# Building the broadcast gate rows with TensorE instead of a round trip through DRAM

### Which function is being tuned?

```python
mod = (jax.nn.silu(c) @ w_mod + b_mod)[:, None, :]
sh_a, sc_a, gt_a, sh_f, sc_f, gt_f = jnp.split(mod, N_MOD, axis=-1)
h = rms_norm(x, g_mix) * (1.0 + sc_a) + sh_a
p = h @ w_in
...
mixed = jnp.concatenate([y_r, y_m], axis=-1).astype(x.dtype) @ w_out
x = x + gt_a * mixed
h2 = rms_norm(x, g_ffn) * (1.0 + sc_f) + sh_f
x = x + gt_f * moe(h2.reshape(B * T, D), w_router, b_router, w_up, b_up, w_down, b_down).reshape(B, T, D)
```

### Which lines change?

The three arrays are no longer loaded from DRAM. The four gate chunks are copied to `modr` like the other modulation chunks. After rg, TensorE makes gateF_p, gateF_s, gateA_p and gateA_s: the prompt's with one column of the identity, repeated over 128 columns, as the stationary matrix, the samples' with the selectors. Six more PSUM banks' worth of results pass through the ring, and ScalarE copies them out. gateA_p and gateA_s lie over `modr`, so ScalarE copies gateA_p only when the products of gateA_s are done. SyncE's stores, their wait, the loads, and the two waits for the loads are gone. Two semaphores more are reserved for each of two lists, and not used.

```diff
--- before.py
+++ after.py
@@ -227,7 +227,7 @@
         o += 2 * NSEQ * (HD + 1)
         QM = at(o, 2, NSEQ, 72); QMF = at(o, 2, 576); o += 1152
         vmask0 = at(o, 2, 4, HD); convrow = at(o, D); lgTm = at(o, NTOK); o += 1024
-        Cst = at(o, 2, H, HD + 1); gst = at(o, 4, 128); o += 2 * H * (HD + 1)
+        Cst = at(o, 2, H, HD + 1); o += 2 * H * (HD + 1)
         sT = at(o, H, 128); cbuf = at(o, KD, 27); o += 512
         tmpB = at(o, H, 128); o += 512
         km = at(o, NT, 512); o += 1536
@@ -263,8 +263,8 @@
                 sems[name] = ctx.enter_context(nc.semaphore(name))
             return sems[name]
 
-        loaded = [S(f"slot{c}_loaded") for c in range(4)]
-        used = [S(f"slot{c}_used") for c in range(4)]
+        loaded = [S(f"slot{c}_loaded") for c in range(6)]
+        used = [S(f"slot{c}_used") for c in range(6)]
         UP, DOWN = 8, 4
         PIECES = UP + DOWN
         piece_in = [S(f"piece{c}_in") for c in range(PIECES)]
@@ -315,7 +315,7 @@
         CH = (["mod0", "mod1", "mod2", "mod3", "mqk0", "mod4", "mqk1", "mod5", "rq", "mod10", "rk", "mod11",
                "mv", "rv", "rg", "mo", "mod6", "mod7", "mod8", "mod9", "out0", "out1"])
         NCH = len(CH)
-        USES = [len(range(c, NCH, 4)) for c in range(4)]
+        USES = [len(range(c, NCH, 4)) if c < 4 else 0 for c in range(6)]
 
         def chunk_source(name):
             if name.startswith("mod"):
@@ -343,12 +343,10 @@
                 if c == "rv":
                     OUTS += [f"rT{h}" for h in range(2 * H)]
                 if c == "rg":
-                    OUTS += ["gateA_s"]
+                    OUTS += ["gateF_p0", "gateF_p1", "gateF_s0", "gateF_s1", "gateA_p0", "gateA_p1", "gateA_s"]
         Q = {n: q for q, n in enumerate(OUTS)}
         NQ = len(OUTS)
         TURN_BANKS = (6, 7, 0, 1, 0, 1, 4, 5)
-        GATE_ROWS = {4: 0, 5: 1, 10: 2, 11: 3}
-        GATES_IN = 3
         GROUPS = [(0, 0), (1, 0), (0, 1), (1, 1), (0, 2), (1, 2)]
 
         def tok(t):
@@ -373,17 +371,6 @@
                     sp.wait_ge(S("projected"), Q["mod11"] + 1)
                     load_state(0)
                     load_state(1)
-                if n == 14:
-                    sp.wait_ge(S("evacuated"), Q["mod11"] + 1)
-                    sp.wait_ge(S("conv_done"), 1)
-                    sp.wait_ge(S("cbuf_ready"), 1)
-                    rows = a["gate_rows"].rearrange("r (n u c) -> r n u c", n=4, u=4)
-                    for u in range(4):
-                        sp.dma_start(rows[:, :, u, :], gst[32 * u:32 * u + 32]).then_inc(S("gates_out"), 16)
-                    sp.wait_ge(S("gates_out"), 16 * 4)
-                    sp.dma_start(gateF_p, a["gate_rows"][0:1, D:2 * D].to_broadcast([128, D])).then_inc(S("gates_in"), 16)
-                    sp.dma_start(gateA_p, a["gate_rows"][0:1, 0:D].to_broadcast([128, D])).then_inc(S("gates_in"), 16)
-                    sp.dma_start(gateF_s[0:64, :], a["gate_rows"][1:1 + NSEQ, D:2 * D].unsqueeze(1).to_broadcast([NSEQ, TS, D]))                        .then_inc(S("gates_in"), 16)
                 if n == 18:
                     sp.wait_ge(S("evacuated"), Q["rT7"] + 1)
                     sp.dma_start(brow_late[0:12, :], a["b_mod"][0].rearrange("(n c) -> n c", n=12)).then_inc(S("brow_late_in"), 16)
@@ -522,13 +509,32 @@
                 pe.wait_ge(S("sel_in"), 16)
                 pe.wait_ge(S("evacuated"), Q["mod11"] + 1)
 
+                def prompt(name, n):
+                    bank_free(Q[name])
+                    for u in range(4):
+                        last = pe.matmul(psum[:, Q[name] % BANKS, 128 * u:128 * u + 128],
+                                         ident[:, 32 * u:32 * u + 1].to_broadcast([128, 128]), modr[:, n, :],
+                                         start=True, stop=True)
+                    last.then_inc(S("projected"), 1)
+
+                prompt("gateF_p0", 10)
+                prompt("gateF_p1", 11)
+                for n in range(2):
+                    name = f"gateF_s{n}"
+                    bank_free(Q[name])
+                    for u in range(4):
+                        last = pe.matmul(psum[0:64, Q[name] % BANKS, 128 * u:128 * u + 128], selS[:, u, :],
+                                         modr[:, 10 + n, :], start=True, stop=True)
+                    last.then_inc(S("projected"), 1)
+                prompt("gateA_p0", 4)
+                prompt("gateA_p1", 5)
                 bank_free(Q["gateA_s"])
                 for n in range(2):
                     for u in range(4):
                         v = u // 2
                         c = 256 * n + 128 * (u % 2)
                         last = pe.matmul(psum[64 * v:64 * v + 64, Q["gateA_s"] % BANKS, c:c + 128], selS[:, u, :],
-                                         gst[:, n, :], start=True, stop=True)
+                                         modr[:, 4 + n, :], start=True, stop=True)
                 last.then_inc(S("projected"), 1)
 
             SPREADS = {("mv", 0): (0, 0), ("mv", 1): (0, 1), ("mv", 2): (1, 0), ("rv", 0): (1, 1),
@@ -1088,8 +1094,7 @@
             act.wait_ge(S("zeroed"), 1)
             evac("c", [(cT[:, :, 0:9], psum[:, 0, 0:256].rearrange("p (k c) -> p k c", k=KD)[:, :, 0:9])])
             def evac_mod(n):
-                dst = gst[:, GATE_ROWS[n], :] if n in GATE_ROWS else modr[:, n, :]
-                evac(f"mod{n}", [(dst, psum[:, bq(f"mod{n}"), 0:128])])
+                evac(f"mod{n}", [(modr[:, n, :], psum[:, bq(f"mod{n}"), 0:128])])
 
             def evac_modT(n):
                 src = psum[:, bq(f"modT{n}"), 0:128].rearrange("p (t c) -> p t c", t=4)[:, :, 0:9]
@@ -1202,6 +1207,13 @@
                         act.activation(v, v, ACT.Exp)
                     act.activation(cdec[:, 0, 0:4], cdec[:, 0, 0:4], ACT.Exp).then_inc(S("exps_done"), 1)
                 if name == "rg":
+                    for u in range(2):
+                        evac(f"gateF_p{u}", [(gateF_p[:, 512 * u:512 * u + 512], bank(Q[f"gateF_p{u}"]))])
+                    for u in range(2):
+                        evac(f"gateF_s{u}", [(gateF_s[0:64, 512 * u:512 * u + 512], bank(Q[f"gateF_s{u}"], 64))])
+                    act.wait_ge(S("projected"), Q["gateA_s"] + 1)
+                    for u in range(2):
+                        evac(f"gateA_p{u}", [(gateA_p[:, 512 * u:512 * u + 512], bank(Q[f"gateA_p{u}"]))])
                     evac("gateA_s", [(gateA_s, bank(Q["gateA_s"]))])
                     act.wait_ge(S("evacuated"), Q["rg_2"] + 1)
                     for t in range(NT):
@@ -1225,7 +1237,6 @@
             act.wait_ge(S("intra_done"), 2)
             act.copy(comb[:, 1].rearrange("p (a h) e -> p a h e", a=2), pair_view(2, HD + 1)).then_inc(S("combined"), 1)
             act.wait_ge(S("state_done"), 2)
-            act.wait_ge(S("gates_in"), 16 * GATES_IN)
             act.copy(Cst[:, 1].rearrange("p (a h) e -> p a h e", a=2), pair_view(6, HD + 1)).then_inc(S("carried"), 1)
             for j in range(1, 4):
                 late_rows(j)
@@ -1788,7 +1799,6 @@
                 z = (mo if kind else rg)[0:n, t, :].rearrange("p (h d) -> p h d", h=H)
                 TT(z, nrm[0:n], z, ALU.mult).then_inc(S("y_ready"), 1)
 
-            dve.wait_ge(S("gates_in"), 16 * GATES_IN)
             weigh_scores(0)
             combine(0)
             weigh_scores(1)
@@ -2089,7 +2099,6 @@
     give("biases", biases.reshape(NE, 4, 768).transpose(1, 0, 2).reshape(128, 768))
     for name, shape in _OUTS:
         aps[name] = nc.dram_tensor(f"out_{name}", shape, mybir.dt.float32, kind="ExternalOutput").ap()
-    aps["gate_rows"] = nc.dram_tensor("gate_rows", (32, 2 * D), mybir.dt.float32, kind="Internal").ap()
     build(nc, aps)
     r = run_bass_kernel_spmd(nc, [arrays], core_ids=[0])
     return tuple(r.results[0][f"out_{name}"] for name, _ in _OUTS)
```

### What does the profiler show before the change?

How to read it: one execution, slowest core, us unless ns; L and a number is a source line. 1 busy time by engine, 2 the same in 40 slices (tenths; PEclk the granted TensorE clock), 3 DMA queues, 4 the chain that set the end, 5 groups by cost and what they waited for, 6 DMA issues and landing times.

```text
span 1325.2 us, 23156 instructions
## 1 busy us (share of the span) xinstructions
PE 1195.8 (90%) x8746; PEld 555.7 (42%) x8749; DVE 386.1 (29%) x850; ACT 218.3 (16%) x363; POOL 65.6 (5%) x148
## 2 busy tenths in 40 slices
PE   5999999998899999988999997899878998987895
PEld 4655547645344443433333442343232343432352
DVE  0173215637323212222212321121122221221136
ACT  3012331012112111111111111101111111111111
POOL 1010001323000000000000000000000000000002
PEclk9999999888899999998999998899888998998998
DMA  9935525783469999999999999999999999999992
GB/s 371 359 134 189 216 117 198 213 325 145 191 237 423 422 422 422 422 422 422 422 422 422 385 423 422 421 417 378 422 422 422 422 422 422 421 422 422 422 422 100
DMA packets 80892, 467.19 MB, mean 353 GB/s; under 512 B 8698, under 2 KB 26942, under 8 KB 28762
## 3 DMA queue, kind: packets, MB, share of 16 engines
q1 hardware_dynamic: 77834, 460.44, 85.3%
q10 hardware_dynamic: 2640, 5.68, 1.3%
q0 software_dynamic: 384, 0.59, 0.2%
HBM read 459.66 MB, written 6.42 MB: 352 GB/s over the span
## 4 chain that ended last, share of the span: by engine, by line
PE 62%; DMA 21%; SPq 10%; DVE 4%; issue 2%; ACT 1%; POOL 1%; POOLq 0%; DVEq 0%; ACTq 0%
DMA mem<-in_w_up 20%; PE psum L963 16%; PE psum L999 11%; SPq L419 10%; PE psum L1009 8%; PE psum L619 6%; PE psum L934 4%; PE psum L600 3%; PE psum L806 2%; PE psum L623 2%; PE psum L475 2%; PE psum L727 1%; DMA mem<-in_mod_chunks 1%; PE psum L1031 1%; PE psum L967 1%
## 5 line engine op out<-in xcount | busy, mean ns | idle before, releaser
L963 PE MATMUL psum<-mem 128*32 128x512 f32 (+2 forms) x2432 | 409.8, 633 | 79.1 <-DMA mem<-in_w_up 69.4
L963 PEld LDWEIGHTS psum<-mem 128*32 128x32 f32 (+2 forms) x2432 | 115.8, 123 | 361.3 <-issue 202.8
L999 PE MATMUL psum<-mem 128*32 128x512 f32 (+3 forms) x1024 | 210.9, 594 | 0.0
L1969 DVE TENSOR_SCALAR mem<-psum 128x256 f32<-128x256 f32 (+3 forms) x32 | 19.2, 601 | 587.0 <-PE psum L967 587.0
L1009 PE MATMUL psum<-mem 128*128 128x512 f32 (+1 forms) x396 | 156.9, 607 | 3.2 <-issue 1.5
L1988 DVE TENSOR_TENSOR mem<-mem,psum 128x1024 f32<-128x1024 f32 (+1 forms) x96 | 100.3, 1045 | 104.4 <-PE psum L1009 104.4
L999 PEld LDWEIGHTS psum<-mem 128*32 128x32 f32 (+3 forms) x1024 | 80.3, 127 | 103.4 <-issue 97.7
L934 PEld LDWEIGHTS psum<-mem 128*128 128x128 bf16 x2304 | 84.1, 101 | 22.0 <-issue 21.8
L934 PE MATMUL psum<-mem 128*128 128x64 bf16 (+1 forms) x2304 | 88.0, 202 | 0.0
L1329 ACT ACTIVATE mem<-mem 128x256 f32<-128x256 f32 (+3 forms) x32 | 17.9, 559 | 418.0 <-DVE mem L1969 418.0
L619 PE MATMUL psum<-mem 128*128 128x512 f32 x192 | 84.2, 595 | 0.0
(11 more groups left out here) (258 smaller groups left out, 804.9 us busy)
## 6 DMA issues: line engine op xcount, KB each, us to landing
mem<-in_w_up SPq DMA_DIRECT2D x256, 1024.0 KB, 25.1
mem<-in_w_down SPq DMA_DIRECT2D x128, 1024.0 KB, 18.2
mem<-in_mod_chunks SPq DMA_DIRECT2D x12, 2048.0 KB, 12.7
mem<-in_in_chunks SPq DMA_DIRECT2D x8, 2048.0 KB, 10.3
mem<-in_out_chunks SPq DMA_DIRECT2D x2, 2048.0 KB, 10.0
mem<-in_x_prompt ACTq DMA_DIRECT2D x2, 1024.0 KB, 6.4
mem<-in_state_ret SPq DMA_DIRECT2D x4, 512.0 KB, 8.7
mem<-in_state_mlstm_c SPq DMA_DIRECT2D x4, 512.0 KB, 7.8
```

The source lines that it names most:

```text
L963: last = pe.matmul(out, xg[:, c, cols], moving, start=(c == 0), stop=False)
L999: last[c] = pe.matmul(psum[slots * q:slots * q + slots, 6 + u, :], turned, piece_slot(UP + c, 2, D)[:, piece % 2, 512 * u:512 * u + 512], ...
```

### How long did it take before?

| what | value |
|---|---|
| median of 3 runs | 1327.07 us (1326.51 to 1333.05) |
| profiled execution | 1327.07 us, span 1325.2 us |
| PE busy | 1195.8 us, 90% of the span |
| DVE, ACT, POOL busy | 386.1, 218.3, 65.6 us |
| HBM traffic | 459.66 MB read, 6.42 MB written, 352 GB/s over the span |
| mean granted TensorE clock | 0.956 |
| 160 to 187 us: PE, ACT busy; clock; DMA share | 26.52, 7.36 us; 1.00; 0.21 |
| 187 to 207 us: PE, ACT busy; clock; DMA share | 19.95, 4.80 us; 1.00; 0.28 |
| 230 to 285 us: PE, ACT busy; clock; DMA share | 48.25, 5.06 us; 0.84; 0.80 |
| chain by engine | PE 62%, DMA 21%, SPq 10%, DVE 4%, issue 2% |

### What happened to the run time?

The kernel now needs 0.7% more time.

| | before | after |
|---|---|---|
| median | 1326.79 us (1323.51 to 1333.05, 6 runs) | 1337.82 us (1332.58 to 1338.20, 6 runs) |
| ratio, 95% interval | | 1.007 (1.0044 to 1.0097) |
| beside each other a second time, on one chip | 1327.50 us (19 runs) | 1334.97 us (8 runs), 1.0048 (1.0029 to 1.0068) |
| profiled execution, span | 1327.07, 1325.2 us | 1335.96, 1334.1 us |
| PE, ACT busy | 1195.8, 218.3 us | 1201.8, 221.7 us |

What follows compares the result with a forecast made beforehand. The prediction took TensorE to set the pace around the change, with everything up to the first expert following in series. It added 2.6 us of new products to 1327.1 us, about 1329.7, and predicted 1329.6 us, range 1325.5 to 1333.0 us.

Steps and rivals of the forecast that it cites:

- TensorE sets the pace at this place: From rg's end to mo's end the chain of waits is TensorE alone, with 0.29 us of issue between its groups.
- a delay there reaches the end: What delays TensorE near 187 us should move the end by as much; later transfers run at 422 GB/s nearly throughout.
- the transfers through DRAM held nothing up: Removing seven transfers issued at 121.0 to 125.9 us takes away nothing that ends the chain.
- ScalarE's copies stay beside TensorE: Six more copies, 0.59 us each, 3.5 us in all, fit ScalarE's 21.3 us of waiting; perhaps 0.2 us lost.
- strongest way to end slower: TensorE waits for bank copies one by one, 3.5 us atop 2.6, plus a lower clock later: about 1335 us.
- the price of the twenty-four products: Added products of 128 columns on TensorE, between rg and mo, put 2.3 to 2.7 us on the path.
- The sixteen prompt products: Sixteen full 128x128 products added on TensorE, priced by the scores' row, where sixteen were said to take 1.78 us.
- the eight products of 64 rows: Added on TensorE: 0.07 us each as in gateA_s, up to 0.11 as in the scores, 0.6 to 0.9 us.

### Why was the prediction wrong?

The prediction was 1329.6 us, between 1325.5 and 1333.0 us, from 2.3 to 2.7 us of new products on TensorE and nothing else of weight. The changed kernel took 1337.82 us in the first comparison and 1334.97 us in the second, beside 1326.79 and 1327.50 us before.

The main cause of the slower time is the added work of TensorE between the rg and mo projections. The new products take 5.89 us there, on an engine that has no idle time at that place, and mo's first product comes 5.85 us later behind the end of rg. With these products alone put into the kernel before, the median rose by 6.6 us (1.0037, interval 1.0019 to 1.0054); with each of them issued twice in the changed kernel, TensorE lost 11.17 us there and the median stood 9.96 us over the kernel before (1.0067, interval 1.0043 to 1.0091).

- **Right: TensorE sets the pace at this place, and a delay there reaches the end.** The chain of waits from rg to mo is TensorE alone in both kernels, and from the first expert's first product to the end it is 982.4 us before and 981.7 us after. The expert stage gives nothing back. How much of a delay reaches the end is known only roughly: 6.6 us for 5.53 us of delay with the products alone, 9.96 us for 11.17 us with all of them twice, each known to some microseconds.
- **Right: the transfers through DRAM held nothing up.** The changed kernel with them put back took 1335.68 us, beside 1334.97 us without them. Without them the load of rg's weights is issued at 119.8 us in place of 126.6 us, and rg ends no earlier.
- **Right: ScalarE's copies stay beside TensorE.** After the 0.29 us of issue TensorE runs through all the gate products and into mo without a gap, and ScalarE waits for it. With the products left out and the copies kept, the copies did stand in the way, for 1.26 us: they are hidden only because the products are there. The prediction's strongest way to end slower, TensorE waiting for one copy after another and a lower clock later on, came to about 1335 us. That is near the 1334.97 us measured, but by chance: the first half of it did not happen, and no run shows the second.
- **Wrong: the price of the twenty-four products, put at 2.3 to 2.7 us and measured at 5.89 us.** This is the step that failed: the way of the delay was right, and this term of the sum was less than half its size. The rows of the trace count two records for one fp32 product. The group of gateA_s says x16, but its loop makes 2 x 4 = 8 products; the score group says x16 and is two calls of 4 heads, 8 products. The prediction took sixteen records for sixteen products and so halved the price: 1.78 us is the price of eight, 0.22 us each. The sixteen prompt products come to 3.56 us by that row, and 4.00 us were measured.
- **Wrong in the same term: the eight products of 64 rows, put at 0.6 to 0.9 us and measured at 1.89 us.** Besides the count, the row taken as a model was another case. gateA_s writes to both halves of the partitions, and so has pairs side by side, 1.08 us for eight. gateF_s writes only to the lower half, and each product then costs 0.236 us, as much as one of 128 rows. Written in halves, the same eight took 1.03 us. The Trainium skill, in "TensorEngine Tiling (Array Packing)", section "Key Properties", says that different tiles of the array can load weights and multiply in parallel. The traces agree: in both halves the records start in pairs 6 to 7 ns apart, in one half about 109 ns apart.
- **The sum with right prices.** 3.56 us for the prompt's rows and, at 0.22 us each, 1.78 us for gateF_s make 5.3 us from rows that were at hand, about 1332.4 us with 1327.07 us before: 0.4% slower, where the prediction gave 0.09 to slower by over 0.5%. Even with the measured 5.89 us the sum is 1333.0 us, the upper end of the range: the wrong price is 3.2 to 3.6 us of a miss of 8.2 us in the first comparison and of 5.4 us in the second. The rest is not explained by any step of the sum.
- **The range was too narrow.** It ended at 1333.0 us, where one of three runs of the kernel before already stood at 1333.05 us. Over 19 runs on one chip that kernel went from 1322.1 to 1337.1 us.

What stays open is what of the measured differences goes beyond 5.9 us. By the medians they were 11.0 us in the first comparison and 7.5 us in the second, by the ratios 9.3 us (1.0070, interval 1.0044 to 1.0097) and 6.4 us (1.0048, 1.0029 to 1.0068). Both intervals hold 1.0044, the first only at its edge, and no stage but the one with the products showed a shift that went with the change. A true cost of 7 or 8 us, with a part that comes from the copies or from where later stretches at the low clock fall, is not excluded; no run has the products and the copies apart with all else equal. From mo's first product to the end, single profiles of the kernel before and of six with added products lie between 1136.2 and 1140.0 us, the kernel before at 1137.6 us.

### What carries over to other kernels?

Before a row's count is used as a price, compare it with the loops of the source: divide the time of the group by the products that the code issues, not by the records in the trace. A round trip through DRAM that was issued some 60 us ahead of the first wait for it cost nothing that could be measured, while its replacement on the engine that sets the pace cost about its full duration, so ask of such a swap first which engine has idle time there. Small products of 64 rows are worth writing to both halves of the partitions: eight of them took 1.03 us by turns and 1.08 us in twos, and 1.89 us in one half.

### What did the runs show of the hardware that was not expected?

- An fp32 product appears as two records. Eight products of 128x128 with 128 columns took 1.78 us in the scores and 2.02 and 1.98 us in the gate rows, 0.22 to 0.25 us each.
- A product of 64 rows in one half costs about as much as one of 128 rows: 1.89 us for eight, against 1.98 us. Written to both halves by turns, two of them start 6 to 7 ns apart, and eight take 1.03 us.
- The same program varies by microseconds from one execution to the next. Identical code up to the end of rg got there at 186.22 us in one profile and at 190.84 us in another; the full clock was first granted at 19.5 us in the one and at 27.4 us in the other, which is some 3 us of it, and a stretch at the low clock near 38 us is 1.6 us. Of two profiles of the changed kernel, one had the end of rg at 187.95 us and the first expert at 352.43 us, the other 190.75 and 353.55 us.
